# Three pieces of modulation weights move from the wide buffer to the raw ring, ahead of the attention core

### Which function is being tuned?

```python
for l in range(DEPTH):                       # DEPTH = 2, D_MODEL = 1024
    mp = split(silu_ctx @ mod_w[l] + mod_b[l], 6)      # context tokens
    ms = split(silu_c @ mod_w[l] + mod_b[l], 6)        # latent tokens
    hp, hs = modulate(xp, g1, mp[0], mp[1]), modulate(xs, g1, ms[0], ms[1])
    if l % 2 == 0:   # 128 context + 256 latent tokens; q, k, v projections, then 8 heads
        out_p, out_s = attn_context(hp), attn_latent(hs)
    else:
        out_p, out_s = ssd_mixer(hp), ssd_mixer(hs)
    xp, xs = xp + mp[2] * out_p, xs + ms[2] * out_s
    xp, xs = xp + mp[5] * grouped_moe(...), xs + ms[5] * grouped_moe(...)
```

### What does the change do?

The core's first three pieces (`CORE_MODS[:RAW]`, RAW = 3) are put into the stream of the raw ring, behind the last pieces used in the value projections. Their loads are issued after those of the first two wide pieces, and each waits until the ring's slot is free. The wide buffer holds the other 29 pieces. Each piece's matmuls and their place in the order are the same, and so are the bytes.

```diff
+CORE_MODS = [piece for pieces in PIECES_AT for piece in pieces]
+RAW_MODS = CORE_MODS[:RAW]
...
     stream += [("mod", (0, 1, i)) for i in range(LATE_EARLY, MOD_PIECES)]
+    stream += [("mod", piece) for piece in RAW_MODS]
     for i in range(4):
         stream.append(("split", f"wo{i}"))
...
-CORE_MODS = [piece for pieces in PIECES_AT for piece in pieces]
...
-WIDE_MODS = FIRST_MODS + CORE_MODS
+WIDE_MODS = FIRST_MODS + CORE_MODS[RAW:]
...
-            for pos in range(RAW, AT["wo0"]):
+            for pos in range(RAW, AT[RAW_MODS[0]]):
                 load(pos)
-            for i, name in enumerate(CORE_MODS):
+            for i, name in enumerate(CORE_MODS[RAW:]):
                 if i == 0:
                     finished(sp, JOB["ak3"])
                 if i == 2:
+                    for pos in range(AT[RAW_MODS[0]], AT["wo0"]):
+                        load(pos)
                     finished(sp, JOB["va2"])
                 slot, use = WIDE_AT[name]
                 if i >= MOD_SLOTS:
                     sp.wait_ge(mod_used, MOD_NO[BEFORE_IT[name]] + 1)
-                if i == len(CORE_MODS) - WO_KEPT:
+                if i == len(CORE_MODS) - RAW - WO_KEPT:
                     for pos in range(AT["wo0"], AT["wo0"] + RAW):
                         load(pos)
```

### Where does the old version spend its time?

One profiled execution on the slowest core, in us unless ns is written; L12 is line 12 of the kernel. 1 busy time (PEld: TensorE's weight loads), 2 busy tenths in 40 slices (PEclk: granted clock), 3 DMA queues, 4 the chain that ended last, 5 costly groups with the idle time before them and its releaser, 6 DMA issues.

```text
span 1139.0 us, 16858 instructions
## 1 busy us (share of the span) xinstructions
PE 1048.8 (92%) x5704; PEld 828.2 (73%) x5704; DVE 715.1 (63%) x1184; ACT 648.3 (57%) x1180; POOL 279.2 (25%) x235
## 2 busy tenths in 40 slices
PE   4899998899989999999799998999969989999997
PEld 1685664446947788887499997899859956788885
DVE  0553592524356889987656665778765125888994
ACT  2523542436254788886556446787865242688870
POOL 0540740001302000000626664344445601000000
PEclk9899999999998999999899998999989998999999
DMA  9554436994038999996513337565530306999963
GB/s 386 210 209 157 175 143 252 423 421 185 5 141 345 400 411 411 411 411 264 177 37 115 112 138 232 154 189 158 177 121 6 143 17 242 385 411 410 400 253 129
DMA packets 86367, 266.71 MB, mean 234 GB/s; under 512 B 7328, under 2 KB 39584, under 8 KB 73248
## 3 DMA queue, kind: packets, MB, share of 16 engines
q1 hardware_dynamic: 78496, 243.30, 56.8%
q0 software_dynamic: 2880, 12.58, 2.9%
q10 hardware_dynamic: 4928, 10.01, 2.4%
HBM read 245.68 MB, written 15.47 MB: 229 GB/s over the span
## 4 chain that ended last, share of the span: by engine, by line
PE 66%; DMA 10%; DVE 9%; ACT 6%; issue 4%; POOL 3%; SPq 1%; ACTq 0%; POOLq 0%; DVEq 0%
PE bank L2244 16%; PE bank L2246 15%; PE bank L2245 15%; DMA modw<-wide_mods 4%; PE bank L2268 3%; PE bank L2526 2%; PE bank L2798 2%; POOL wlo L779 2%; DMA h_blk<-h_rows,tok_of 2%; DMA asq<-lam 2%; PE bank L2501 1%; ACT whi L937 1%; PE bank L2290 1%; ACT seg L1418 1%; DMA y_tok<-y_rows,slot_of 1%
## 5 line engine op out<-in xcount | busy, mean ns | idle before, releaser
L779 POOL TENSOR_TENSOR wlo<-raw,whi 128x512 fp32r<-128x512 f32 x112 | 150.5, 1378 | 234.3 <-ACT whi L937 228.5
L2244 PE MATMUL bank<-hhi,whi 128*128 128x384 f32 (+1 forms) x504 | 181.8, 361 | 11.6 <-DVE hlo L1553 9.6
L2245 PE MATMUL bank<-hlo,whi 128*128 128x384 f32 (+1 forms) x504 | 173.9, 345 | 0.0
L2246 PE MATMUL bank<-hhi,wlo 128*128 128x384 f32 (+1 forms) x504 | 173.6, 344 | 0.0
L1946 DVE TENSOR_TENSOR wlo<-raw_more,whi 128x1024 fp32r<-128x1024 f32 x108 | 129.0, 1221 | 19.0 <-ACT whi L1200 17.2
L1946 DVE TENSOR_TENSOR wlo<-raw,whi 128x1024 fp32r<-128x1024 f32 x108 | 128.2, 1219 | 7.4 <-ACT whi L1200 4.9
L1200 ACT CAST whi<-raw_more 128x1024 fp32r<-128x1024 f32 x108 | 111.4, 1049 | 33.4 <-PE bank L2246 29.5
L1200 ACT CAST whi<-raw 128x1024 fp32r<-128x1024 f32 x108 | 111.5, 1053 | 19.0 <-PE bank L2246 11.3
L2244 PE MATMUL bank<-whi,blk_hi 128*128 128x512 f32 x288 | 115.4, 401 | 1.9 <-DVE wlo L1946 1.9
L2244 PEld LDWEIGHTS bank<-hhi,whi 128*128 128x128 f32 (+1 forms) x504 | 96.4, 191 | 25.8 <-issue 15.4
L2246 PE MATMUL bank<-whi,blk_lo 128*128 128x512 f32 x288 | 114.4, 397 | 0.0
(11 more groups left out here) (361 smaller groups left out, 2062.0 us busy)
## 6 DMA issues: line engine op xcount, KB each, us to landing
raw<-experts SPq DMA_DIRECT2D x108, 512.0 KB, 9.2
raw_more<-experts SPq DMA_DIRECT2D x108, 512.0 KB, 9.7
raw<-stream SPq DMA_DIRECT2D x47, 1024.0 KB, 4.9
modw<-wide_mods SPq DMA_DIRECT2D x37, 1024.0 KB, 13.3
rowb<-acs_rows SPq DMA_DIRECT2D x48, 256.0 KB, 4.8
raw<-zw SPq DMA_DIRECT2D x8, 1024.0 KB, 7.6
shared<-shared SPq DMA_DIRECT2D x6, 1024.0 KB, 5.8
h_next<-h_blk SPq DMA_DIRECT2D x9, 512.0 KB, 8.3
```

Source lines behind the costliest of these rows:

```text
L779: ins = pool.tensor_tensor(wlo[:, q % SPL, w], raw[:, pos % RAW, w], whi[:, q % SPL, w].bitcast(F32), ALU.subtract)
L2244: pe.matmul(dst, whi_, xhi_, start=first, stop=False)
L2245: pe.matmul(dst, whi_, xlo_, start=False, stop=False)
L2246: return pe.matmul(dst, wlo_, xhi_, start=False, stop=last)
```

### How long did it take before?

| | |
|---|---|
| median of three runs | 1143.28 us |
| profiled execution, its own time | 1140.87 us |
| its span | 1139.0 us |
| granted clock, mean | 0.97 |
| TensorE busy | 1048.8 us (92%) |
| VectorE busy | 715.1 us (63%) |
| ScalarE busy | 648.3 us (57%) |
| DMA | 266.71 MB, mean 234 GB/s |

### What was predicted before the run?

It took TensorE's path to set the end, with its waits for pieces behind full DMA engines as what counts: 5.4 us of waits less 0.7 us of softmax waits is 4.7 us, giving 1138.6 us, range 1137.0 to 1141.0 us.

### Did it help?

New time over old: 0.9963, so close to no change.

The changed kernel took 1138.77 us, the median of seven runs (1137.76 to 1139.90), against 1143.85 us for the kernel before in seven runs (1142.34 to 1145.90). The ratio is 0.9963, with a 95% interval of 0.9948 to 0.9978: 5.1 us less by the two medians, 4.2 us less by the ratio, whose interval spans 2.5 to 5.9 us. The profiled execution took 1137.76 us, its span 1135.9 us.

The account below looks back on a forecast made before the run.

Parts of the forecast that it names:

- The main cause: Ahead of the attention core, 168 to 181 us: three pieces fetched in the idle DMA stretch spare the full stretch 7.6 us.
- The waits for pieces: TensorE in the core, 181 to 277 us: nearly all of 5.4 us in five waits should go.
- the sum: Attention core: 5.4 us of piece waits gone, less 0.7 us of new softmax waits, gives 4.7 us gained.
- The softmax waits: TensorE in the core: waits for softmax weights, 0.8 us at one line before, take back 0.7 us of gain.
- The clock: TensorE's granted clock in the core: taken as staying at 1.00, so no loss was booked.
- the strongest way to the slower side: Core clock at 0.94 costs 4.7 us; with 1 us of softmax waits, 1144.3 us; chance of slower 0.03.
- its first step: Ahead of the core: three pieces land by about 177 us, leaving 7.6 us less to fetch in the saturated stretch.

Follow-up runs that it names:

- the repeat: Both kernels run again unchanged, against executions of the kernel before: the kernel before 1143.06 us (ratio 0.9997), the changed kernel 1139.70 us (ratio 0.9967).

### Why was the prediction right in its time, and where it missed?

**What was expected.** That three pieces fetched during the value projections would take 7.6 us of bytes out of the core's full stretch and with them nearly all of TensorE's 5.4 us of waits, that 0.7 us would come back as softmax waits, that the clock would stay, and that the kernel would take 1138.6 us in place of 1143.3. It took 1138.77 us against 1143.85.

**The main cause: right, and shown.** That the hole ahead of the core takes work out of its full stretch is what made the kernel faster. The modulation weights of the attention core were bound by their transfers, with an idle DMA just ahead: 0 GB/s from 168 to 181 us, then 413 GB/s for 85 us. Now 236 GB/s flow in those 13 us. With the same ring slots but the three loads held back until the value projections were done, the kernel took 1143.17 us (ratio 1.0011, 0.9995 to 1.0026) against 1139.70 us for the changed kernel beside it, all of the gain gone. With three more megabytes fetched in the core of the kernel before, it took 1149.82 us against 1142.60, that is 7.2 us for 7.6 us of bytes, a part of it by the lower clock behind the longer waits. The place of those bytes in time is the gain, not the number of buffers. The Trainium skill, under "Rules for kernel authors" of DMA: Bandwidth & Descriptors, advises to issue a DMA early, compute, and wait on its semaphore late. The trace agrees here: the three loads were issued from 166.4 us, had landed by about 176.5 us (177 forecast) and were first used at 181.2 us. The same page of the Trainium skill gives 435 GB/s under "Specifications" as the ceiling of the fabric; the full stretch ran at 413, just under it.

**The waits for pieces: right, but the term was the largest of four.** There were 5.4 us in five waits in the trace that the sum was made from, and 4.6, 4.2 and 4.2 us in three more traces of the kernel before; none was left in both traces of the changed kernel. The sum had no term for the clock behind these waits: in those three traces it fell to the lower level between 192 and 200 us, right behind the longest wait of about 3 us, and that drop of about 1.7 us is gone in the changed kernel as well.

**The softmax waits: small, as allowed.** The waits for the softmax weights were 1.4 us before and 1.7 us after, 0.3 us back of the 0.7 allowed.

**The stores of the outputs: missed.** The prediction let 0.7 us of the gain come back, all of it as softmax waits, and had no term for a store. ScalarE must not write the first attention output before `new_ak`, `new_av`, `new_ckv` and `new_kr` are stored, since two of them lie on its memory. They are issued when the value projections end and share the DMA engines with the megabyte pieces; `new_kr`, 32 KB, was issued at 182.93 us and landed 23.1 us later. The chain of waits of the changed core runs through it:

```profile
182.93 23.09 DMA new_kr<-kr
206.88 0.76 ACT e_sb L1121 x3
```

Before, TensorE came to that point late enough (ScalarE waited 2.2 us); now ScalarE waits 5.3 us, and in a second trace of the changed kernel TensorE lost 1.19 + 0.60 = 1.8 us there.

**The clock: missed.** The prediction kept it at 1.00 in the core and named a fall to 0.94 as the strongest way to the slower side. The fall came: 0.94 from 181 to 266 us. With the waits gone TensorE works steadily up to the 1.4 to 2.0 us pauses in which it waits for ScalarE ahead of a turn of the modulation rows (a few matmuls, at four places of the core, that mark its progress), and behind five of the six such pauses in two traces it ran at the lower level of 1.2 GHz, against one of twelve in four traces of the kernel before. That the steadier work is the reason is not shown: with six extra scores ahead of each pause of the changed kernel, pauses of 1.8, 1.4 and 1.4 us had no drop behind them; with the loads held back, and with three more megabytes in the kernel before, one of three had. Each drop costs about 1.7 us. The three of one trace are 5.1 us of lost clock, near the 4.7 us that the prediction had priced. The time did not go to the slower side all the same. In the mean of the traces the core gained 4.6 us of waits for pieces, lost about 2.6 us more to the clock (4.3 against 1.7), 0.9 us to the stores and 0.3 us to the softmax; that leaves 0.8 us, near the 1.1 us by which the core got shorter. In the first trace of the changed kernel alone: 4.0 us of lead at the first turn; to the second 0.8 us saved at one wait, and about 1.7 lost to a drop that also covers the wait for the stores; to the third a drop; to the last 0.5 saved and a drop; 0.8 us left.

**What stays open.** The core, from its first scores to the last turn, got shorter by 0.8 us in one pair of traces and by 1.1 us over all (mean of four cores before 96.1, of two after 95.0), while the medians fell by 5.1 and 2.6 us in two comparisons. The rest is not seen in the core. Behind the last turn the same code took 861.9, 862.5, 863.3 and 866.4 us in the four traces of before, and 860.2 and 864.0 us in the two of after; executions differ there by more than what is sought, and nothing in the change reaches there but its timing. With the loads held back it was 857.4 us, the shortest of all. That the clock lost in the core is given back behind it was not shown: over ten executions each the mean granted clock of the whole span was 0.969 for both kernels, and the clock lost behind the last turn, by the rows of the traces about 26 to 28 us in the kernel before, was about 24 us in one trace of the changed kernel and 29 us in the other. So the 4.7 us of the prediction met the median with parts that the traced core does not show: its first step holds, its sum was not confirmed piece by piece. That the median came within 0.2 us of the forecast was luck; in the repeat the two kernels stood 2.6 us apart.

**The pauses.** With three extra matmuls in each of the three pauses the changed kernel took 1135.46 us and the kernel before 1139.83 us, 3.3 and 2.8 us less than without (1138.77 and 1142.60; against the repeat of the changed kernel, 1139.70, it is 4.2 us). The drops at the turns were gone in both traces, and the mean granted clock of the kernel before with them was 0.972 over nine executions, against 0.968 over twelve without. But its core was no shorter: 96.8 us, 1.0 us longer by extra matmuls that outlast two of the pauses by 0.5 us each. So that gain lies outside the core, and how is open. The Trainium skill, in TensorE: Matmul & The Clock Gate under "What's actually happening", says that a hardware block sets the clock by how busy TensorE has been recently, and that it knows two levels. The two levels are seen here; why 1.4 us of pause brought a drop in one kernel and mostly not in the other no run here shows.

### What carries over to other kernels?

Where transfers are at the ceiling in one stage, look at the stage ahead: an idle DMA and a buffer that comes free there are worth the engine's waits in the full stage, here 4.2 to 5.4 us where 7.6 us of transfers were moved; holding the same loads back is the run that proves it. Before booking the waits as gain, look for what was hidden behind them: a small store queued among large loads that something must wait for, and the clock of an engine that now has fewer pauses, but still some. Compare places of progress inside the stage, not only its ends, and take several traces when the difference is under half a per cent.

### What did the hardware show that was not expected?

A 32 KB store took 23.1 us to land while megabyte loads kept the DMA engines full (24.0 us in the kernel before). Drops of the granted clock followed pauses of only 1.4 to 2.0 us, lost 1.7 us of clock each, and one of them was absent at the same pause in another execution. And useless matmuls in TensorE's way, some 1.3 us at each of three places (six scores of 0.21 us, by the 0.42 us from one pair to the next), with the pauses hardly shorter (5.1 us in place of 5.3, the last turn's with them), made the changed kernel no slower: 1136.39 us against 1139.70 us.
